# A second mixing block whose projections run in another order, with the gate products by halves

**Profile.** The page is one execution under the profiler, slowest core; times in us unless marked ns, Lnnn a source line. Parts: engine busy times, 40 slices in busy tenths (PEclk is TensorE's granted clock), DMA queues, the critical chain, the costliest instruction groups (busy, mean ns, idle before and its releaser), DMA issues.

```text
span 3332.7 us, 40463 instructions
## 1 busy us (share of the span) xinstructions
PE 3278.7 (98%) x15346; PEld 2728.9 (82%) x15346; DVE 1901.5 (57%) x2391; ACT 1621.1 (49%) x2308; POOL 186.0 (6%) x195
## 2 busy tenths in 40 slices
PE   8999999999999999999999999999999899999999
PEld 7888888888888888888978888888888778888887
DVE  5466555455554545455565675646665657664655
ACT  6455544444443444344454465445554746553553
POOL 0022200010000000001000200000000010000000
PEclk9999999999999999999999999999999899999999
DMA  7845566666666666665656566666665446666664
GB/s 243 233 133 152 166 178 193 193 185 199 186 189 190 189 190 186 194 184 170 198 160 188 162 191 185 189 190 185 187 187 164 152 130 194 184 188 191 186 186 158
DMA packets 323920, 608.79 MB, mean 183 GB/s; under 512 B 19468, under 2 KB 46424, under 8 KB 323120
## 3 DMA queue, kind: packets, MB, share of 16 engines
q1 hardware_dynamic: 320256, 594.05, 59.3%
q0 software_dynamic: 3504, 12.52, 1.4%
HBM read 603.22 MB, written 3.28 MB: 182 GB/s over the span
## 4 chain that ended last, share of the span: by engine, by line
PE 95%; DVE 3%; ACT 1%; DMA 1%; issue 0%; POOL 0%; SPq 0%; DVEq 0%; ACTq 0%
PE ps L309 29%; PE ps L311 29%; PE ps L310 29%; PE ps L366 2%; DVE w_lo L295 1%; PE ps L469 1%; PE ps L493 1%; PE ps L327 1%; PE ps L329 1%; PE ps L328 1%; PE ps L458 0%; DMA raw<-w_in 0%; ACT w_hi L284 0%; ACT late L1321 0%; PE ps L495 0%
## 5 line engine op out<-in xcount | busy, mean ns | idle before, releaser
L295 DVE TENSOR_TENSOR w_lo<-raw,w_hi 128x1024 fp32r<-128x1024 f32 (+3 forms) x1138 | 1368.9, 1242 | 773.6 <-ACT w_hi L284 770.7
L284 ACT ACTIVATE w_hi<-raw 128x1024 fp32r<-128x1024 f32 (+3 forms) x1138 | 1143.0, 1044 | 655.2 <-DMA raw<-w_mlp_out 129.9
L309 PE MATMUL ps<-w_hi,l_hi 128*128 128x512 f32 (+3 forms) x2800 | 1090.6, 390 | 11.7 <-DVE w_lo L295 7.0
L311 PE MATMUL ps<-w_hi,l_lo 128*128 128x512 f32 (+3 forms) x2800 | 1078.4, 385 | 0.0
L310 PE MATMUL ps<-w_lo,l_hi 128*128 128x512 f32 (+3 forms) x2800 | 1077.4, 385 | 0.0
L309 PEld LDWEIGHTS ps<-w_hi,l_hi 128*128 128x128 f32 x2800 | 527.7, 188 | 116.3 <-DVE w_lo L295 8.4
L311 PEld LDWEIGHTS ps<-w_hi,l_lo 128*128 128x128 f32 x2800 | 527.4, 188 | 104.0
L310 PEld LDWEIGHTS ps<-w_lo,l_hi 128*128 128x128 f32 x2800 | 528.0, 189 | 98.3
L309 PE MATMUL ps<-w_hi,m_hi 128*128 128x512 f32 (+1 forms) x1536 | 598.9, 390 | 8.7 <-DVE main L2106 5.5
L311 PE MATMUL ps<-w_hi,m_lo 128*128 128x512 f32 (+1 forms) x1536 | 594.7, 387 | 0.0
L310 PE MATMUL ps<-w_lo,m_hi 128*128 128x512 f32 (+1 forms) x1536 | 594.5, 387 | 0.0
(11 more groups left out here) (326 smaller groups left out, 1763.9 us busy)
## 6 DMA issues: line engine op xcount, KB each, us to landing
raw<-ffn_up SPq DMA_DIRECT2D x256, 512.0 KB, 3.7
raw<-w_in SPq DMA_DIRECT2D x176, 512.0 KB, 3.6
raw<-w_mlp_in SPq DMA_DIRECT2D x128, 512.0 KB, 3.7
raw<-w_mlp_out SPq DMA_DIRECT2D x128, 512.0 KB, 3.9
raw<-ffn_down SPq DMA_DIRECT2D x128, 512.0 KB, 3.9
raw<-ab_w_in SPq DMA_DIRECT2D x64, 512.0 KB, 3.6
raw<-w_branch SPq DMA_DIRECT2D x48, 512.0 KB, 3.9
raw<-cd_w_in SPq DMA_DIRECT2D x40, 512.0 KB, 3.7
```

Source lines behind the costliest of these rows:

```text
L284: nc.scalar.activation(w_hi[:, k % RING, 0:n], raw[:, k % RING, 0:n], ACT.Copy).then_inc(hi_done, 1)
L295: nc.vector.tensor_tensor(w_lo[:, k % RING, 0:n], raw[:, k % RING, 0:n], w_hi[:, k % RING, 0:n].bitcast(F32), ALU.subtract).then_inc(lo_do ...
L309: nc.tensor.matmul(o, xh, hi[:, j, :], start=first and j == 0, stop=False)
L311: m = nc.tensor.matmul(o, xl, hi[:, j, :], start=False, stop=last and j == len(kts) - 1)
```

**Starting point.**

| quantity | value |
| --- | --- |
| time, median of 3 runs | 3332.03 us (3331.55 to 3333.26) |
| profiled execution, its time | 3334.49 us |
| its span | 3332.7 us |
| TensorE matmul busy | 3278.7 us (98%) |
| VectorE busy | 1901.5 us (57%) |
| ScalarE busy | 1621.1 us (49%) |
| mean granted clock of TensorE | 0.995 |
| ScalarE high split of a chunk (L284), mean | 1044 ns |
| VectorE low split of a chunk (L295), mean | 1242 ns |
| ScalarE copying out a block's two row tiles (L1336) | 1.27 us |
| ScalarE, one gate group of four sigmoids (L1631) | 1.57 us |
| ScalarE table load | 1.28 us |
| ScalarE GELU of one turned block (L1652) | 1.02 us |
| VectorE product of 128x2048 (L2216, L2218) | 2.29 us |
| TensorE, one gate round of eight records (L1262) | 1.89 us |
| TensorE waits of 2540 to 2680 us beyond the five shown below: L366 on ACT L1336, L458 on L2275 | 1.0 us, 1.2 us |

**Reference program.**

```python
def mixer_cd(h, positions, w_in, ...):          # h: 256 x 2048
    z = h @ w_in                                # 2048 x 2880
    c_q, c_kv, k_rope, x_lru, y_gate = split(z, [512, 256, 64, 1024, 1024])
    q  = rms_norm(c_q, q_norm_g) @ w_q_up       # 512 x 1536: 8 heads of 128 + 64
    kv = rms_norm(c_kv, kv_norm_g) @ w_kv_up    # 256 x 2048: 8 heads of 128 + 128
    q_rope, k_rope = rope(q[..., 128:]), rope(k_rope)
    c_out = attention(q, kv, q_rope, k_rope)    # causal by chunks of 64
    xc = causal_dwconv(x_lru, conv_w, conv_b)   # 4 taps
    r = sigmoid(blockdiag(xc, wa) + ba)         # 8 blocks of 128 x 128
    i = sigmoid(blockdiag(xc, wx) + bx)
    a = exp(-8 * r * softplus(-lam))
    s = scan(s -> a * s + sqrt(1 - a**2) * (i * xc))   # over the tokens
    d_out = s * gelu(y_gate)
    return concat([c_out, d_out]) @ w_out       # 2048 x 2048
```

**Change tried.** The projection order becomes cq, ckv with rope, x0, x1, y0, then `w_q_up`, then y1, then `w_kv_up`. The gate rounds go by halves of the tiles (`wa` and `wx` of tiles 0 to 3, then of 4 to 7) instead of by weight: two in y0, one ahead of `w_q_up`, one behind its first chunk. The turn of y0 falls in `w_q_up`, that of the rotated keys and queries in y1, that of y1 in `w_kv_up`. VectorE rotates keys ahead of the x convolutions and queries ahead of the scans; it acknowledges turns (`taken`) between its scans and splits. The product of scan and GELU, and the high and low part of it, are done by halves; the output projection waits for each half by itself. Buffers move with it: one half of `gy` goes into `main`, `qrow` into `m_rows`, and the weight chunks get one numbering through the block. `splits(a, b)` is the split of chunks a to b-1 of the block; chunks 0 to 39 are the five projections, 40 and 41 the gate weights (loaded but not split), 42 to 47 `w_q_up`, 48 to 55 y1, 56 to 59 `w_kv_up`, and from 60 on the output projection. In the diff the removed lines of ScalarE's and VectorE's bodies are left out; they stand in the kernel above.

```diff
-        zx, zy = view(main, 1664, 2, 1024), view(main, 3712, 2, 1024)
+        zx, zy = view(main, 1664, 2, 1024), view(main, 0, 2, BW)
         rr, ii = view(main, 1664, 8, TOK), view(main, 3712, 8, TOK)
         xin, xc = view(main, 5760, 8, 3 + TOK), view(main, 7832, 8, TOK)
         mul = view(main, 5760, 8, TOK)
-        decay_a, gy = view(late, 0, 8, TOK), view(late, 2048, 8, TOK)
+        decay_a, gy = view(late, 0, 8, TOK), (view(late, 2048, 4, TOK), view(main, 3712, 4, TOK))
         zq, zkv = m_rows[:, :, 0:1536], l_rows[:, :, 1536:3584]
...
-        qrow, kr2, krT = view(main, 1664, 2, 8, ROPE), view(main, 2688, 2, P), main[:, 10112:10368]
-        qrT = view(late, 2944, 4, TOK)
+        qrow, kr2, krT = m_rows[:, :, 3584:4096].rearrange("p t (h c) -> p t h c", h=8), view(cst, 0, 2, P), main[:, 10112:10368]
+        qrT = view(late, 3072, 4, TOK)
...
-        CD_BLOCKS = ((832, 512), (1344, 512), (1856, 512), (2368, 512), (0, 512), (512, 320))
-        CD_LRU = 4
+        CD_BLOCKS = ((0, 512), (512, 320), (832, 512), (1344, 512), (1856, 512), (2368, 512))
+        CD_W, CD_QU, CD_Y1, CD_KU, CD_END = [O2 + n for n in (40, 42, 48, 56, 60)]
+        U_QU, U_Y1, U_KU = U_CD + 5, U_CD + 8, U_CD + 9
...
+            for b, (c, w) in enumerate(CD_BLOCKS[:5]):
+                load_block(sp, Q_CD, wcd, 0, c, width=w, k0=O2 + 8 * b)
+            for x, name in enumerate(("lru_wa", "lru_wx")):
+                load_chunk(sp, Q_CD, CD_W + x, d[name].rearrange("(n p) c -> p n c", p=P))
             for c in range(6):
-                load_chunk(sp, Q_UP, O4 + c, d["w_q_up"][:, 256 * c:256 * (c + 1)].rearrange("(k p) n -> p k n", p=P))
+                load_chunk(sp, Q_CD, CD_QU + c, d["w_q_up"][:, 256 * c:256 * (c + 1)].rearrange("(k p) n -> p k n", p=P))
+            for c in range(NCH):
+                if c < 2:
+                    sp.wait_ge(lru_pe, 3 + c)
+                load_block(sp, Q_CD, wcd, 256 * c, CD_BLOCKS[5][0], nch=1, k0=CD_Y1 + c)
             for c in range(4):
-                load_chunk(sp, Q_UP, O4 + 6 + c, d["w_kv_up"][:, BW * c:BW * (c + 1)].rearrange("(k p) n -> p k n", p=P))
+                load_chunk(sp, Q_CD, CD_KU + c, d["w_kv_up"][:, BW * c:BW * (c + 1)].rearrange("(k p) n -> p k n", p=P))
...
             def lru_round(n):
+                h, x = n // 2, n % 2
                 if n == 0:
-                    pe.wait_ge(lo_done, 8 * (Q_CD + CD_LRU) + O2 + 2)
                     pe.wait_ge(squares_done, 64)
-                    pe.wait_ge(lru_v, 1)
                 else:
                     pe.wait_ge(lru_a, n)
-                x = n // 2
-                pe.wait_ge(raw_in[O2 + x], 16 * (Q_CD + CD_LRU + 1))
-                lw = raw[:, O2 + x, :].rearrange("p (n c) -> p n c", n=LRU_T)
+                if n == 2:
+                    pe.wait_ge(lo_done, 8 * Q_CD + CD_W + 2)
+                pe.wait_ge(lru_v, 1 + h)
+                pe.wait_ge(raw_in[(CD_W + x) % RING], 16 * (Q_CD + (CD_W + x) // RING + 1))
+                lw = raw[:, (CD_W + x) % RING, :].rearrange("p (n c) -> p n c", n=LRU_T)
                 for j in range(4):
-                    t = 4 * (n % 2) + j
+                    t = 4 * h + j
                     m = nc.tensor.matmul(pool_out[:, j, :], lw[:, t, :], xc[:, t, :], start=True, stop=True)
-                    if (n, j) == (0, 0):
+                    if (n, j) == (2, 0):
                         m.then_inc(chunk_used, 2)
                 m.then_inc(lru_pe, 1)
-            for b, (c, w) in enumerate(CD_BLOCKS):
-                def each(c, b=b):
-                    if (b, c) == (CD_LRU, 0):
-                        lru_round(1)
-                    if c == 3 and 0 < b < 5:
-                        z = zx if b < 3 else zy
-                        turn(pe, T_CD + b - 1, z[:, :, BW * ((b - 1) % 2):BW * ((b - 1) % 2 + 1)], (acc_free, U_CD + b))
-                    if b == CD_LRU and c in (3, 4):
-                        lru_round(c - 1)
-                    if (b, c) == (5, 3):
-                        turn(pe, T_CQ, zc[:, :, 0:BW], (acc_free, U_CD + 5))
-                if b == CD_LRU:
+            def x0_each(c):
+                if c == 1:
+                    turn(pe, T_CD, zc[:, :, 0:BW], (acc_free, U_CD + 1))
+                if c == 4:
+                    turn(pe, T_CD + 1, zc[:, :, BW:BW + 256], (acc_free, U_CD + 2), n=2)
+            def x1_each(c):
+                if c == 3:
+                    turn(pe, T_CD + 2, zx[:, :, 0:BW], (acc_free, U_CD + 3))
+            def y0_each(c):
+                if c == 3:
+                    turn(pe, T_CD + 3, zx[:, :, BW:2 * BW], (acc_free, U_CD + 4))
+                if c == 5:
                     lru_round(0)
-                if b == 0:
-                    first_block(1, Q_CD, O2, acc(U_CD % 2))
-                    continue
-                mm_block(pe, Q_CD + b, U_CD + b, (U_CD + b) % 2, lh, k0=O2 if b < CD_LRU else O4, w=w, each=each)
-            turn(pe, T_CQ + 1, zc[:, :, BW:BW + 256], (acc_free, U_CD + 6), n=2)
-            pe.wait_ge(lhs_ready, T_CQ + 2)
+                if c == 7:
+                    lru_round(1)
+            def y1_each(c):
+                if c == 1:
+                    turn(pe, T_CD + 5, kr2, (rope_v, 2), n=1)
+                if c == 4:
+                    turn(pe, T_CD + 6, qrow.rearrange("p t h c -> p t (h c)"), (rope_v, 3))
+            first_block(1, Q_CD, O2, acc(U_CD % 2))
+            for b, each in ((1, None), (2, x0_each), (3, x1_each), (4, y0_each)):
+                mm_block(pe, Q_CD, U_CD + b, (U_CD + b) % 2, lh, k0=O2 + 8 * b, w=CD_BLOCKS[b][1], each=each)
+            lru_round(2)
+            pe.wait_ge(lhs_ready, T_CD + 2)
             for c in range(6):
-                u = U_UP + c // 2
+                u = U_QU + c // 2
                 pe.wait_ge(acc_free, u - 1)
-                mm_chunk(pe, Q_UP, O4 + c, mh, (8, 9, 10, 11), ps[:, 2 * (u % 2):2 * (u % 2) + 2, 256 * (c % 2):256 * (c % 2 + 1)], True, True, 256)
+                mm_chunk(pe, Q_CD, CD_QU + c, mh, (8, 9, 10, 11), ps[:, 2 * (u % 2):2 * (u % 2) + 2, 256 * (c % 2):256 * (c % 2 + 1)], True, True, 256)
+                if c == 0:
+                    lru_round(3)
+                if c == 1:
+                    turn(pe, T_CD + 4, zy[:, :, 0:BW], (acc_free, U_CD + 5))
+            mm_block(pe, Q_CD, U_Y1, U_Y1 % 2, lh, k0=CD_Y1, each=y1_each)
             for c in range(4):
-                u = U_UP + 3 + c
+                u = U_KU + c
                 pe.wait_ge(acc_free, u - 1)
-                mm_chunk(pe, Q_UP, O4 + 6 + c, mh, (12, 13), acc(u % 2), True, True)
-            turn(pe, T_QR, kr2, (rope_v, 2), n=1)
-            turn(pe, T_QR + 1, qrow.rearrange("p t h c -> p t (h c)"), (rope_v, 3))
-            pe.wait_ge(lhs_ready, T_QR + 2)
-            pe.wait_ge(acc_free, U_UP + 7)
+                mm_chunk(pe, Q_CD, CD_KU + c, mh, (6, 7), acc(u % 2), True, True)
+                if c == 1:
+                    turn(pe, T_CD + 7, zx[:, :, 0:BW], (acc_free, U_Y1 + 1))
+            pe.wait_ge(lhs_ready, T_CD + 7)
+            pe.wait_ge(acc_free, U_KU + 3)
             pe.wait_ge(squares_done, 68)
-            mixer_out(Q_CDO, O6, U_CDO, (lru_v, 4), um, N_L, E_L, G_L)
+            mixer_out(Q_CDO, O6, U_CDO, um, N_L, E_L, G_L)
             last_chunks(2, Q_CDO, O6 + OUT_ENDS[2], 0, acc(0), True)
...
+            splits(8, 12)
+            act.wait_ge(norm_v, 2)
+            evict(0, 8, lambda tt: zc[:, tt, 0:BW])
+            splits(12, 20)
+            evict(1, 16, lambda tt: zc[:, tt, BW:CD_X], w=320)
+            splits(20, 21)
             squares(zc[:, :, 0:512], 0, ssp)
             squares(zc[:, :, 512:768], 1, ssp)
+            splits(21, 22)
+            turn_hi(act, T_CD, tiles(mh, 8), pk[:, PACK["q_norm"]:PACK["q_norm"] + 4])
+            splits(22, 24)
             act.wait_ge(stat_v, 9)
             nc.scalar.activation(ST["root"], ST["mean"], ACT.Sqrt)
             nc.scalar.activation(ST["root2"], ST["mean2"], ACT.Sqrt).then_inc(stat_a, 1)
+            turn_hi(act, T_CD + 1, tiles(mh, 6), pk[:, PACK["kv_norm"]:PACK["kv_norm"] + 2], n=2)
+            splits(24, 28)
+            evict(2, 24, lambda tt: zx[:, tt, 0:BW])
+            splits(28, 30)
+            act.wait_ge(rope_v, 1)
+            nc.scalar.activation(sinv, ang, ACT.Sin)
+            nc.scalar.activation(half, ang, ACT.Sin, scale=0.5).then_inc(rope_a, 1)
+            splits(30, 32)
+            turned(T_CD + 2, xin[:, 0:4, 3:])
+            splits(32, 36)
+            evict(3, 32, lambda tt: zx[:, tt, BW:2 * BW])
+            splits(36, 40)
+            turned(T_CD + 3, xin[:, 4:8, 3:])
+            lru_gates(0)
+            splits(40, 42)
+            lru_gates(1)
+            splits(42, 43)
+            evict(4, 40, lambda tt: zy[:, tt, 0:BW])
+            splits(43, 44)
+            lru_gates(2)
+            splits(44, 45)
+            lru_gates(3)
+            splits(45, 47)
```

(214 more changed lines are left out.)

6 lines of the change are left out of this document (removed).

**Predicted.** The prediction took the kernel as bound by TensorE, busy 98% of the span. Waits falling by about 6.5 us plus some 4 us of clock made 10.5 us, hence 3321.5 us, range 3314 to 3330.

**Effect.** The edit hardly moved the run time (-0.41%).

| | before | after |
| --- | --- | --- |
| time, median | 3331.81 us (6 runs) | 3318.32 us (6 runs) |
| range of the runs | 3329.93 to 3333.47 us | 3316.83 to 3321.14 us |
| ratio | | 0.9959, 95% interval 0.9949 to 0.9969 |
| profiled span | 3332.7 us | 3315.5 us |

The change saves 13.5 us (0.41%). The prediction was 3321.5 us, range 3314 to 3330.

The account below looks back on a forecast made before the run.

Parts of the forecast that it names:

- TensorE sets the time and only its gaps and its clock can pay: Whole kernel: TensorE busy 98% of the span; the change pays only by idle time and clock in the second mixing block.
- about 14 us of old waits go: Second mixing block, after 2540 us: of 15.7 us of TensorE waits, all go but the 1.7 us between gate rounds.
- the 9.2 us of new waits: Second mixing block: tighter packing adds TensorE waits of 2 + 0.5 + 1.7 + 5 = 9.2 us.
- a gate round right behind its forerunner waits 2 us, and the first q_up split 0.5 us: Gate round 2 waits about 2 us for one group of sigmoids; the q_up split behind it costs 0.5 us more.
- q_up's last chunk is split 1.7 us late: End of the six q_up chunks: stepping through ScalarE's order, the last chunk's split comes 1.7 us late.
- y1's first chunk waits 5 us behind tanh: Start of y1: some 5 us late, its splits standing behind ScalarE's tanh and a 2.3 us product on VectorE.
- fewer gaps give back 4 us of clock: Second mixing block: fewer TensorE gaps return some 4 us of reduced clock, beside about 6.5 us fewer waits.
- ScalarE would starve TensorE for over 20 us: ScalarE's queue around exp, GELU and tanh: several gaps, lower clock behind each, about 3340 us; chance of slower 0.06.

**Why the prediction was right, and where its terms were off.**

The main cause: before, TensorE stood idle at the end of the block for 7.6 us and then ran its first attention steps at 1.2 GHz. Of the 7.6 us, 6.4 were waits for VectorE's rotations of keys and queries, and 1.2 us a wait for ScalarE's copy of the turned queries, which ended at 2661.66 us (kernel before; the low part of the recurrence on VectorE had ended at 2660.8 us):

```profile
2660.64 1.02 ACT L1706 ACTIVATE late<-ps 128x1024 f32<-128x1024 f32 x1 [5.25 <-PE ps L366]
```

```profile
2661.77 0.69 PE L458 MATMUL ps<-ident_sb,m_rows 128*128 128x128 f32 x2 [1.17 <-DVEq L2275]
```

The change puts this work beside matmuls. With only this end rearranged and the old projection order kept, the kernel took 3320.6 us against 3330.5 us of the kernel before: 9.9 of the 13.5 us. With only the query rotation and the rotary turns put back behind the last chunk, the changed kernel took 3325.4 us, 5.1 us under the kernel before and not 13.5.

- **That TensorE sets the time and only its gaps and its clock can pay: right.** TensorE is busy for 99% of the span after, and the mixing block, timed from its first product to the end of the first product block of the feed-forward part behind it, shrank by 13.4 us, of which 7.7 us are waits (15.7 to 8.0 us).
- **That about 14 us of old waits go: right.** The waits for the cq split (2.7 us), m_lo (2.7), the copy of zc (1.0), the rotations (2.7 and 3.7) and the start of attention (1.2) are no longer there. The working then took the 9.2 us of new waits from all 15.7 us, although it had kept 1.7 us of them, between gate rounds; taken from 14 us they leave 4.8 us and not 6.5. This did no harm, by luck: the old wait of 1.7 us went too, as only one gate round waits after.
- **That a gate round right behind its forerunner waits 2 us, and the first q_up split 0.5 us: right in kind,** 1.7 and 0.3 us. The profile names no releaser for the 1.7 us, but they end at 2581.69 us, behind a group of four sigmoids that ends at 2581.59 us.
- **That q_up's last chunk is split 1.7 us late: too large,** 0.4 us. Another wait of 0.9 us two chunks earlier was not foreseen; its cause is in the last section.
- **That y1's first chunk waits 5 us behind tanh: right place, too long,** 3.4 us. I counted three table loads up to tanh, and the trace has two: tanh starts at 2602.37 us, right behind the eviction. The chain to TensorE is unbroken: tanh ends at 2605.67 us, the product on VectorE follows it, then the split, and TensorE goes on at 2609.28 us. So those 1.28 us account for most of the error of 1.6 us. With tanh moved behind the first two splits of y1 this wait vanished and the block was 2.3 us shorter, which the medians of the runs do not resolve. The product in the changed kernel:

```profile
2605.71 2.29 DVE L2287 SCALAR_TENSOR_TENSOR main<-main 128x2048 f32<-128x2048 f32 x1 [3.11 <-ACT main L1656]
```

- **That 1.2 us would be waited ahead of the first output chunk was not seen.** The wait ends at 2647.47 us, with VectorE's low split of that chunk. All new waits together are 8.0 us, where the sum had 9.2.
- **That fewer gaps give back 4 us of clock: right in kind, too small.** TensorE stood at 1.2 GHz for 20.4 us of the block before and for 3.4 us after, and 5.7 us of the gain are no waits. The 4 us were an estimate from the mean clocks of two stretches of 20 us (0.86 and 0.80); the waits at the end alone were followed by 10.2 us at the lower level. The two misses, 1.2 us of waits and 1.7 us of clock, point the same way and are nearly all of what lies between the 3321.5 us predicted and the 3318.3 us measured.
- **That ScalarE would starve TensorE for over 20 us: did not happen.** Its queue around exp, GELU and tanh costs 0.4 and 3.4 us.

The Trainium skill, "TensorE: Matmul & The Clock Gate", Part 1, says that the clock is gated by how busy TensorE has been. The trace agrees: each of the three low stretches of before (3.4, 6.8 and 10.2 us) begins in a wait or less than 2 us behind one. The runs add when such a stretch costs little: with 3.8 us of extra wait in the same gap the time at 1.2 GHz doubled, yet the block grew by 3.8 us only, since the additional half fell on idle time.

The Trainium skill, "ScalarE: Activation LUTs", under "What ACT_TABLE_LOAD costs", gives 1283 ns for the load and 2.66 us with a drain. The trace has the load at 1.28 us, and from the end of the eviction before it (2593.43 us) to the first exponential (2594.75 us) pass 1.3 us in all, so here a load costs the smaller number.

What stays open: the block of the changed kernel is 3.1 us shorter than that with only the end rearranged. This is the front of the block as a whole, and one profile of each shows it; the medians put it at 3.6 us, but the intervals of the two ratios overlap. Its parts (cq first, y1 between the up-projections, gates by halves) were not tried by themselves.

**What to carry to other kernels.**

Where one engine is busy nearly all the time, list its few waits and look at what runs on the other engines just before each: work of a few microseconds that stands behind the last product belongs beside earlier ones, and that can be had without reordering the products. Price a gap at its length plus the slow clock that TensorE works through behind it, here 3.7 us on top of 6.2 us for the end of the block. When a queue is packed tighter, step through it with durations from the trace and take table loads from the trace too, and expect part of a removed wait to come up again a few chunks later, as 2.3 of 3.4 us did here.

**What the runs showed of the hardware.**

A VectorE split that takes 1.2 us took 4.8 us while GpSimd ran its product of 128x2048 beside it. The line L295 between 2590 and 2598 us of the changed kernel (min, median, max in ns), and GpSimd's timeline there:

```profile
L295 DVE TENSOR_TENSOR w_lo<-raw,w_hi x2: 1212/3012/4811, 2591.4 to 2596.1; 128x1024 fp32r<-128x1024 f32 x2
```

```profile
2590.47 4.62 POOL L919 TENSOR_TENSOR main<-main 128x2048 f32<-128x2048 f32 x1 [137.10 <-ACT main L1644]
```

The split began at 2591.4 us and ended at about 2596.2 us, 1.1 us behind the product's end at 2595.1 us, as if it had stood still until then; TensorE waited 0.9 us for it. The kernel before shows the same (same view, 2590 to 2600 us):

```profile
L295 DVE TENSOR_TENSOR w_lo<-raw,w_hi x3: 811/812/3162, 2594.1 to 2597.9; 128x640 fp32r<-128x640 f32 x2, 128x1024 fp32r<-128x1024 f32 x1
```

There GpSimd's product ran from 2591.6 to 2596.2 us, and a split that began at 2594.1 us took 3.2 us and ended at 2597.3 us, again 1.1 us behind it. In the kernel with only the end of the block rearranged the product ended at 2592.6 us and the split, 3.3 us long, at 2593.7 us, 1.1 us behind it as well. If the split would else have taken its 1.2 us, some 1.9 of the 2.7 us that TensorE waited for it before are GpSimd's; this is an estimate. The Trainium skill, "SBUF — State Buffer", in "SBUF: two separate sides", says that VectorE with two SBUF inputs and GpSimd share a port pair that the one that starts first holds for its whole instruction, where the GpSimd instruction reads SBUF too. The traces agree: in all three GpSimd's product had started first. No run here moved GpSimd's product by itself, so that it holds the split up is read from these times, which are rough for GpSimd, and not tested.
